# Weight units fetched in pairs: rows of 32 KB, six raw slots and four hi halves

## The chip, the cores and the metric

The kernel runs on the 8 cores of one Trainium2 chip. All cores run the same program, each on 64 of the 512 tokens (core 0 also has the start of the sequence), and nothing is exchanged between them: each reads all the weights for itself. The time is that of the slowest core, in microseconds (us). Before the change it is 764.59 us, the median of 3 runs (764.07 to 766.85).

## The reference

One layer of a decoder block with `D_MODEL` 2048, 512 tokens and float32 throughout. Three sub-layers follow each other, and each ends with an RMSNorm whose result is added to the residual:

```python
h = rmsnorm(x, mix_pre_g)
a_in, b_in, gates = split(h @ w_in)            # w_in: 2048 x 7168
a = a_val * sigmoid(a_gate)                    # branch A: GLU,
a = silu(layernorm(causal_depthwise_conv(a)))  # 31 taps, LayerNorm, swish
y_a = a @ w_a_out                              # 1024 x 2048
y_b = (pooled_mix(b_in, pool_w) * pool_scale) @ w_b_out   # branch B, 1024 x 2048
x = x + rmsnorm((sigmoid(g_a) * y_a + sigmoid(g_b) * y_b) @ w_o, mix_post_g)

up = causal_depthwise_conv(rmsnorm(x, ffn_pre_g) @ w_up)  # 2048 x 11264, 3 taps
x = x + rmsnorm((gelu(u_gate) * u_val) @ w_down, ffn_post_g)   # 5632 x 2048

e = (p @ w_ple) * sigmoid(x @ w_ple_gate)      # 256 x 2048 and 2048 x 2048
x = x + rmsnorm(e, ple_post_g)
```

## The kernel before, in words

A core has few tokens (64 of its own, with halo rows 66 or 96) and all the weights. The tokens are the stationary operand of the matmuls, and the weights stream past them once. They are cut into **units** of 2 MB: 128 partitions by 4096 float32 values, that is 16 KB a partition. The list `UNITS` has them in the order of use: 12 of `w_in` for the conformer and pooling inputs, 8 for the gate of branch B, one of `pool_w` (1 MB), 4 of `w_b_out`, 8 of `w_in` for the gate of branch A, 4 of `w_a_out`, 8 of `w_o`; then for each of 11 FFN blocks two units of `w_up` for the gate, two for the value, and, two blocks behind, two of `w_down`; at last one of `w_ple` and 8 of `w_ple_gate`. In memory each row of a unit has a pad of 1 KB behind it (`ROW`).

SyncE issues all weight transfers from one queue, in that order. Unit `u` goes to slot `u % RAW_SLOTS` of the tile `raw`, of five slots, and is issued (line 354) when TensorE has used both halves of the unit five back (the wait on `halves_used`, line 344). The units of `w_ple_gate` behind the first are cut into pieces of 1 MB, the last into four of 0.5 MB (`PIECES`, issued at line 352), each with a semaphore of its own; the others have one semaphore for each slot (`raw_in`).

Most units are multiplied as a split of float32 into two parts. For each half of a unit (1 MB) ScalarE converts the half into a tile `hi` (`split` of ScalarE, line 637; `HI_SLOTS`, five halves; it waits for the landing, and for TensorE to have used the half that sat in the slot), VectorE subtracts it from `raw` in place and leaves `low` (line 947), and TensorE multiplies both parts: 12 matmuls of 512 columns for a half in `three_pass` (lines 396 and 398), 8 in `packed_half` (line 542), where the two parts of the tokens stand side by side. The last matmul of a half raises `halves_used`. `w_b_out` and `w_ple` are used as they are (lines 414 and 587), with a wait for their landing on TensorE, and so are `pool_w` (line 470) and the first half of `w_ple_gate` (line 604).

Each engine goes through its own list in a fixed order, written out by hand: the work around the splits (GLU, taps, pooling, norms, gates, the FFN's convolution and GELU) stands at set places between the halves. Between `w_o` and `w_up`, and between `w_down` and `w_ple_gate`, there is a norm over the tokens, on which the next matmuls depend: after the last `w_down` half ScalarE copies the sums (line 879), VectorE adds, scales and normalises (lines 1197 to 1214), TensorE transposes (line 421).

Of the kernel before, what the change touches and what calls it, by code (L numbers as in the profile page):

```python
# [26 lines left out]
P = 128  # L27
# [31 lines left out]

ROW = UNIT + 256  # L60
RAW_SLOTS = 5
HI_SLOTS = 5

# [8 lines left out]
U_POOL = len(UNITS)  # L72
UNITS += [("pool_w",)]
U_OUT_B = len(UNITS)
# [20 lines left out]

PLAIN = ("pool_w", "w_b_out", "w_ple")
SPLIT = [(u, h) for u, unit in enumerate(UNITS) for h in range(2) if unit[0] not in PLAIN and (u, h) != (U_GATE, 0)]
SPLIT_NO = {half: n for n, half in enumerate(SPLIT)}


LAST = len(UNITS) - 1
PIECES = {**{u: 2 for u in range(U_GATE + 1, LAST)}, LAST: 4}

# [77 lines left out]
def build(nc, x_rows, columns, consts, p_t, w, gains, out):  # L181
    ctx = ExitStack()
    with ctx:  # L183
# [18 lines left out]
        raw = place("raw", [P, RAW_SLOTS, UNIT], r_raw)  # L202
        low = place("low", [P, RAW_SLOTS, UNIT], r_raw, F32R)
        hi = own("hi", [P, HI_SLOTS, HALF], F32R)

        resid = own("resid", [ROWS, D])
        gain = own("gain", [NEAR, D])
        par = own("par", [P, C_ALL])
# [12 lines left out]

        stage = own("stage", [ROWS, 4, W])
        r_sig = region(D * 4)
        x_squares = place("x_squares", [ROWS, D], r_sig)
        sig_a = place("sig_a", [NEAR, D], r_sig)
        yg = place("yg", [NEAR, D], r_sig)
        fs = place("fs", [OWN, D], r_sig)
# [34 lines left out]
        f_st = own("f_st", [P, LAG + 1, Q, 2, OWN], F32R)  # L262
        pe_rows = own("pe_rows", [OWN, D])
        sg_rows = own("sg_rows", [OWN, W])
# [27 lines left out]

        raw_in = [sem(f"raw_in{s}") for s in range(RAW_SLOTS)]
        x_in = [sem(f"x_in{i}") for i in range(2)]
# [31 lines left out]


        bank_of = lambda t: t % 4
        B_A, B_GATE_B, B_OUT_B, B_GATE_A, B_OUT_A, B_O = 0, 6, 10, 14, 18, 22
# [3 lines left out]
        @body.sync  # L333
        def _(sp):
            for i in range(2):
                part = slice(i * D // 2, (i + 1) * D // 2)
                sp.dma_start(resid[:, part], x_rows[:, part]).then_inc(x_in[i], 16)
            for u, (name, *at) in enumerate(UNITS):

                if u >= RAW_SLOTS:  # L340
                    sp.wait_ge(halves_used, used(u - RAW_SLOTS))
                s, src = u % RAW_SLOTS, w[name]
                if name == "pool_w":
                    sp.dma_start(raw[:, s, 0:HALF], src).then_inc(raw_in[s], 16)
                    continue
                for i in at:
                    src = src[i]
                if u in PIECES:
                    n = UNIT // PIECES[u]
                    for i in range(PIECES[u]):  # L350
                        part = slice(i * n, (i + 1) * n)
                        sp.dma_start(raw[:, s, part], src[:, part]).then_inc(piece_in[u][i], 16)
                    continue
                sp.dma_start(raw[:, s], src[:, 0:UNIT]).then_inc(raw_in[s], 16)
            for n in range(NG):
                sp.wait_ge(y_ready, n + 1)
                sp.dma_start(block(out, n), block(resid, n)[0:OWN]).then_inc(out_done, 16)
            sp.wait_ge(out_done, 16 * NG)
# [15 lines left out]
        def _(pe):  # L374
            def split_half(u, h, products):

                q, steps = SPLIT_NO[u, h], steps_of(u)
                w_hi, w_lo = hi[:, q % HI_SLOTS], low[:, u % RAW_SLOTS, h * HALF:(h + 1) * HALF]
# [31 lines left out]
            def plain_block(u, bank, x_st):  # L410

                pe.wait_ge(raw_in[u % RAW_SLOTS], 16 * (u // RAW_SLOTS + 1))
# [50 lines left out]

            pe.wait_ge(raw_in[U_POOL % RAW_SLOTS], 16 * (U_POOL // RAW_SLOTS + 1))
            pool_w = raw[:, U_POOL % RAW_SLOTS, 0:HALF].rearrange("p (c d) -> p c d", d=PGD)
            for c in range(HC):
                g, d = c // 2, c % 2
                pe.wait_ge(pooled_ready, 1)
                for k in range(2):
                    mm = pe.matmul(ps[:, 6 + c // 4, c % 4 * EXT:(c % 4 + 1) * EXT], pool_w[:, 2 * g + k, d * P:(d + 1) * P],  # L470
                                   pooled[:, 2 * g + k], start=k == 0, stop=k == 1)
                if c % 4 == 3:
                    mm.then_inc(halves_used, 1)
            for n in range(NG):
# [108 lines left out]
            pe.wait_ge(p_in, 16)  # L583
            pe.wait_ge(raw_in[u % RAW_SLOTS], 16 * (u // RAW_SLOTS + 1))
            for k in range(PLE // P):
# [8 lines left out]
            for n in range(NG):  # L594
                pe.wait_ge(pe_ready, n + 1)
                for v in range(2):
                    for h in range(2):
                        if n + v + h == 0:

                            pe.wait_ge(filled, 3)  # L600
                            pe.wait_ge(raw_in[U_GATE % RAW_SLOTS], 16 * (U_GATE // RAW_SLOTS + 1))
# [12 lines left out]
                        packed_half(U_GATE + 2 * n + v, h, lambda k: x3_st[:, k].rearrange("p a t -> p (a t)"), (4 + n,), 8 * v + 4 * h, DC)  # L614
                if n == 1:

                    pe.wait_ge(x3_lo_ready, NG)
                    pe.wait_ge(fg_ready, NG)
                    spread_gain(2, 0, OWN)

        @body.scalar
        def _(act):
            f = nc.scalar.activation

            def split(u, h):

                q, n = SPLIT_NO[u, h], HALF // steps_of(u)
                if q >= HI_SLOTS:

                    before = q - HI_SLOTS  # L630
                    act.wait_ge(halves_used, used(*SPLIT[before]))
                for i in range(steps_of(u)):
                    if u in PIECES:
                        act.wait_ge(piece_in[u][h * steps_of(u) + i], 16)
                    elif (u, h - 1) not in SPLIT_NO:
                        act.wait_ge(raw_in[u % RAW_SLOTS], 16 * (u // RAW_SLOTS + 1))
                    f(hi[:, q % HI_SLOTS, i * n:(i + 1) * n], raw[:, u % RAW_SLOTS, h * HALF + i * n:h * HALF + (i + 1) * n], ACT.Copy).then_inc(hi_ready, 1)  # L637

# [97 lines left out]
            for c in range(HC):  # L736
                act.wait_ge(halves_used, used(U_POOL, c // 4))
                f(mixed[:, c], ps[:, 6 + c // 4, c % 4 * EXT:(c % 4 + 1) * EXT], ACT.Identity, scale=param(C_PSC + c)).then_inc(mixed_ready, 1)
# [199 lines left out]
        def _(dve):  # L938
            op = Count(dve, dve_done)

            def split(u, h):

                q, n = SPLIT_NO[u, h], HALF // steps_of(u)
                for i in range(steps_of(u)):
                    part = slice(h * HALF + i * n, h * HALF + (i + 1) * n)
                    dve.wait_ge(hi_ready, split_count(u, h, i))
                    dve.tensor_tensor(low[:, u % RAW_SLOTS, part], raw[:, u % RAW_SLOTS, part], as_f32(hi[:, q % HI_SLOTS, i * n:(i + 1) * n]),  # L947
                                      ALU.subtract).then_inc(lo_ready, 1)
# [377 lines left out]
```

## Time and profile before

| | |
|---|---|
| Median of 3 runs | 764.59 us (764.07 to 766.85) |
| Profiled execution, its own time | 765.57 us |
| Its span, slowest core (core 6) | 763.8 us (others 758.7 to 763.4) |
| TensorE matmuls busy | 683.8 us (90%) |
| VectorE busy | 635.8 us (83%) |
| ScalarE busy | 571.9 us (75%) |
| DMA | 253.10 MB, mean 331 GB/s, 19,444 packets |
| Weight queue (SyncE's) | 96.5% of 16 engines' span |
| Granted TensorE clock, cores 0 to 7 | 0.963 to 0.979 |

The profile is of one execution on its slowest core; busy times are those of the engines' own work, without waits. A busy TensorE is not at its peak, since the matmuls are pipelined. A wait is named after what ended it. The profiled execution is 0.98 us longer than the median of the runs.

### The profile page before, as it was taken

How to read it: one execution, taken by the hardware profiler on the slowest of the kernel's cores; microseconds unless marked ns; L12 is line 12 of the kernel's file. 1: busy time of each engine (PE TensorE's matmuls, PEld its weight loads, DVE VectorE, ACT ScalarE, POOL GpSimd, SP SyncE). 2: the span in 40 equal slices, each digit the busy share in tenths (PEclk: the TensorE clock that was granted, in tenths of full speed). 3: DMA queues.
4: the chain of work that ended last, by engine and by line, in shares of the span. 5: the costliest groups of instructions: out<-in, count | busy, mean ns of one | idle time of the engine just before them, and what ended most of it. 6: DMA issues, size and time to landing. Idle time of an engine off the chain costs nothing. (4 is left out here: it accounts for less than half of the span.)

```text
span 763.8 us, 7558 instructions; the slowest of 8 cores (758.7 to 763.8 us)
## 1 busy us (share of the span) xinstructions
PE 683.8 (90%) x2820; PEld 406.8 (53%) x2820; DVE 635.8 (83%) x676; ACT 571.9 (75%) x661; POOL 2.5 (0%) x10
## 2 busy tenths in 40 slices
PE   1999999999999998999988979897979797978995
PEld 1665654534545555555655545555545454554663
DVE  2777889689879987889989788888788888887997
ACT  1876999775887867988878676776677776767984
POOL 0000000000000000000000000000000000000000
PEclk9999999999999998999999999999999999999987
DMA  8999999999999999999999999999999999999981
GB/s 257 342 341 336 343 343 336 348 339 348 337 343 346 339 341 348 338 339 340 345 341 338 348 342 342 348 336 342 343 346 341 346 345 342 345 342 340 341 306 33
DMA packets 19444, 253.10 MB, mean 331 GB/s; under 512 B 2228, under 2 KB 2228, under 8 KB 3408
## 3 DMA queue, kind: packets, MB, share of 16 engines
q1 hardware_dynamic: 19120, 251.93, 96.5%
q10 hardware_dynamic: 144, 0.34, 0.2%
q8 instruction: 22, 0.36, 0.2%
q0 software_dynamic: 144, 0.36, 0.2%
q14 instruction: 14, 0.11, 0.0%
HBM read 252.09 MB, written 0.52 MB: 331 GB/s over the span
## 5 line engine op out<-in xcount | busy, mean ns | idle before, releaser
L947 DVE TENSOR_TENSOR low<-raw,hi 128x2048 fp32r<-128x2048 f32 (+1 forms) x229 | 513.9, 2268 | 95.1 <-ACT hi L637 93.9
L637 ACT ACTIVATE hi<-raw 128x2048 fp32r<-128x2048 f32 (+1 forms) x229 | 426.6, 1894 | 90.6 <-DMA raw<-w_up 40.2
L396 PE MATMUL ps<-hi,x_hi 128*66 128x512 f32 x352 | 144.3, 410 | 0.1
L398 PE MATMUL ps<-hi,x_lo 128*66 128x512 f32 x352 | 143.1, 407 | 0.0
L396 PE MATMUL ps<-low,x_hi 128*66 128x512 f32 x352 | 97.0, 398 | 1.7 <-DVE low L947 1.6
L396 PE MATMUL ps<-hi,xg_hi 128*66 128x512 f32 (+1 forms) x224 | 90.4, 404 | 5.2 <-ACT hi L637 5.1
L398 PE MATMUL ps<-hi,xg_lo 128*66 128x512 f32 (+1 forms) x224 | 89.1, 398 | 0.0
L542 PE MATMUL ps<-low,f_st 128*128 128x512 f32 x176 | 54.4, 433 | 31.7 <-DVE low L947 31.4
L396 PEld LDWEIGHTS ps<-low,x_hi 128*66 128x66 f32 x352 | 48.4, 139 | 38.3 <-DVE low L947 5.3
L398 PEld LDWEIGHTS ps<-hi,x_lo 128*66 128x66 f32 x352 | 50.0, 142 | 34.0 <-issue 3.5
L396 PEld LDWEIGHTS ps<-hi,x_hi 128*66 128x66 f32 x352 | 49.8, 141 | 34.2 <-issue 3.2
L396 PE MATMUL ps<-low,xg_hi 128*66 128x512 f32 (+1 forms) x224 | 62.4, 400 | 6.1 <-DVE low L947 5.5
L542 PEld LDWEIGHTS ps<-low,f_st 128*128 128x128 f32 x176 | 31.5, 197 | 51.8 <-DVE low L947 46.9
L542 PE MATMUL ps<-hi,f_st 128*128 128x512 f32 x176 | 51.1, 413 | 5.4 <-ACT hi L637 5.4
L396 PEld LDWEIGHTS ps<-low,xg_hi 128*66 128x66 f32 (+1 forms) x224 | 30.9, 147 | 32.5 <-DVE low L947 17.9
L396 PEld LDWEIGHTS ps<-hi,xg_hi 128*66 128x66 f32 (+1 forms) x224 | 33.4, 149 | 26.8 <-ACT hi L637 7.6
L398 PEld LDWEIGHTS ps<-hi,xg_lo 128*66 128x66 f32 (+1 forms) x224 | 33.4, 149 | 18.0 <-issue 0.3
L716 ACT ACTIVATE product<-a_t,par 128x66 f32<-128x66 f32 x152 | 39.6, 340 | 4.2 <-DVE conv L991 3.8
L542 PEld LDWEIGHTS ps<-hi,f_st 128*128 128x128 f32 x176 | 32.9, 195 | 16.2 <-ACT hi L637 6.8
L414 PE MATMUL ps<-raw,mixed 128*66 128x512 f32 x64 | 27.7, 592 | 1.1 <-issue 1.1
L396 PE MATMUL ps<-hi,m_hi 128*66 128x512 f32 x64 | 25.4, 397 | 0.0
L398 PE MATMUL ps<-hi,m_lo 128*66 128x512 f32 x64 | 25.2, 394 | 0.0
(144 smaller groups left out, 511.4 us busy)
## 6 DMA issues: line engine op xcount, KB each, us to landing
raw<-w_up SPq DMA_DIRECT2D x44, 2048.0 KB, 20.4
raw<-w_in SPq DMA_DIRECT2D x28, 2048.0 KB, 22.0
raw<-w_down SPq DMA_DIRECT2D x22, 2048.0 KB, 20.5
raw<-w_o SPq DMA_DIRECT2D x8, 2048.0 KB, 18.0
raw<-w_ple_gate SPq DMA_DIRECT2D x12, 1024.0 KB, 19.9
raw<-w_b_out SPq DMA_DIRECT2D x4, 2048.0 KB, 18.3
raw<-w_a_out SPq DMA_DIRECT2D x4, 2048.0 KB, 17.8
raw<-w_ple SPq DMA_DIRECT2D x1, 2048.0 KB, 21.1
```

Source lines behind the costliest of these rows:

```text
L396: mm = pe.matmul(o, x_hi[:, first + k, 0:rows], cols, start=is_hi and first + k == 0, stop=not is_hi and first + k == chunks - 1)
L398: pe.matmul(o, x_lo[:, first + k, 0:rows], cols, start=False, stop=False)
L414: mm = pe.matmul(ps[0:NEAR, bank], x_st[:, k, EXT - NEAR:], raw[:, u % RAW_SLOTS, k * W:(k + 1) * W], start=k == 0, stop=k == HC - 1)
L542: mm = pe.matmul(ps[:, banks[b]], x_st(k), part[:, i * W:(i + 1) * W], start=is_hi and k == 0, stop=not is_hi and k == chunks - 1)
L637: f(hi[:, q % HI_SLOTS, i * n:(i + 1) * n], raw[:, u % RAW_SLOTS, h * HALF + i * n:h * HALF + (i + 1) * n], ACT.Copy).then_inc(hi_ready, 1)
L716: f(product[:, n % PRODUCTS, q], a_t[:, c, k:k + NEAR], ACT.Identity, scale=param(C_CAW + k * HC + c)).then_inc(product_ready, 1)
L947: dve.tensor_tensor(low[:, u % RAW_SLOTS, part], raw[:, u % RAW_SLOTS, part], as_f32(hi[:, q % HI_SLOTS, i * n:(i + 1) * n]), ALU.subtract ...
```

## The change

A pair of neighbouring units, `u` and `u + 1` with `u` even, becomes one transfer of 4 MB whose rows are 32 KB in memory (with the same 1 KB of pad behind each) and go into two neighbouring slots. For that there are six slots, so a pair is always in slots 0 and 1, 2 and 3, or 4 and 5. The pair is issued when the second unit of the pair three back is used, and has one semaphore for each pair of slots; whoever reads either unit waits for it (`landed`). Units 0 and 1, `w_ple` and all units of `w_ple_gate` go alone as before, one slot each, six back. To make all pairs fall within one weight, `pool_w` leaves the list of units: it gets a place in a region used before by `x_squares` and after by `sig_a`, goes out just ahead of the first pair of `w_b_out` and has its own two semaphores. The room for the sixth slot comes from `hi` (four halves in place of five) and from two tiles that move onto regions used at other times: `pe_rows` onto `stage`, and `gain` to the region of the FFN's tiles. The wait of ScalarE before it fills a half of `hi` is now for the half four back.

```diff
-ROW = UNIT + 256
-RAW_SLOTS = 5
-HI_SLOTS = 5
+ROW, PAIR_ROW = UNIT + 256, 2 * UNIT + 256
+RAW_SLOTS = 6
+HI_SLOTS = 4
...
-UNITS += [("pool_w",)]
...
+ALONE_IN = (0, 1, U_PLE, U_GATE)
+PAIRS = [u for u in range(2, U_PLE, 2)]
...
+PAIR_COUNT = {u: sum(v % RAW_SLOTS == u % RAW_SLOTS for v in PAIRS[:PAIRS.index(u) + 1]) for u in PAIRS}
...
-        gain = own("gain", [NEAR, D])
...
-        stage = own("stage", [ROWS, 4, W])
+        r_stage = region(4 * W * 4)
+        stage = place("stage", [ROWS, 4, W], r_stage)
+        pe_rows = place("pe_rows", [OWN, D], r_stage)
...
+        pool_w = place("pool_w", [P, HALF], r_sig)
...
-        pe_rows = own("pe_rows", [OWN, D])
+        gain = own("gain", [NEAR, D])
...
+        def landed(eng, u):
+
+            if u in ALONE_IN:
+                eng.wait_ge(alone_in[u], 16)
+            else:
+                eng.wait_ge(pair_in[u % RAW_SLOTS // 2], 16 * PAIR_COUNT[pair_of(u)])
...
+                s = u % RAW_SLOTS
+                if u == U_OUT_B:
+                    sp.wait_ge(total_ready, 1)
+                    sp.dma_start(pool_w[:], w["pool_w"]).then_inc(pool_w_in, 16)
+                if u in PAIRS:
+
+                    if u >= RAW_SLOTS:
+                        sp.wait_ge(halves_used, used(u + 1 - RAW_SLOTS))
+                    i = at[0] // 2 if name in ("w_a_out", "w_b_out", "w_down") else at[0]
+                    sp.dma_start(raw[:, s:s + 2], w[name][i, :, 0:2 * UNIT].rearrange("p (s f) -> p s f", s=2)).then_inc(pair_in[s // 2], 16)
+                    continue
+                if pair_of(u) in PAIRS:
+                    continue
                 if u >= RAW_SLOTS:
                     sp.wait_ge(halves_used, used(u - RAW_SLOTS))
...
-                sp.dma_start(raw[:, s], src[:, 0:UNIT]).then_inc(raw_in[s], 16)
+                sp.dma_start(raw[:, s], src[:, 0:UNIT]).then_inc(alone_in[u], 16)
...
-                        act.wait_ge(raw_in[u % RAW_SLOTS], 16 * (u // RAW_SLOTS + 1))
+                        landed(act, u)
...
+    def in_pairs(a):
+
+        out = np.zeros((a.shape[0] // 2, P, PAIR_ROW), np.float32)
+        out[..., :2 * UNIT] = a.reshape(-1, 2, P, UNIT).transpose(0, 2, 1, 3).reshape(-1, P, 2 * UNIT)
+        return out
```

## Rows read from the trace of the kernel before

**Rows 1.** The page's 40 slices of the span: DMA busy tenths, GB/s moved.

```profile
DMA  8999999999999999999999999999999999999981
GB/s 257 342 341 336 343 343 336 348 339 348 337 343 346 339 341 348 338 339 340 345 341 338 348 342 342 348 336 342 343 346 341 346 345 342 345 342 340 341 306 33
```

**Rows 2.** Stretches of core 6: us, busy us by engine, PEclk, DMA share, GB/s.

```profile
20.00:120.00 100.00, 96.74 (x404) 60.62 (x405) 81.86 (x61) 83.58 (x108) 0.00 (x0) 1.00 1.00 341
550.00:690.00 140.00, 119.30 (x493) 72.63 (x492) 116.16 (x118) 99.61 (x89) 0.32 (x1) 0.98 1.00 344
710.00:730.00 20.00, 18.76 (x69) 13.06 (x70) 18.29 (x15) 17.88 (x20) 0.00 (x0) 0.90 1.00 343
730.00:748.00 18.00, 16.65 (x61) 11.05 (x62) 16.86 (x12) 16.55 (x19) 0.00 (x0) 0.81 0.72 246
```

**Rows 3.** Waits of SyncE's queue, from 20 to 700 us: total us, times, longest.

```profile
SPq L354 <- PE ps L396: 492.4, 83, 22.5
SPq L354 <- PE ps L542: 112.4, 19, 8.8
```

**Rows 4.** DMA issues: count, KB each, median us from issue to landing.

```profile
raw<-w_up SPq DMA_DIRECT2D x44, 2048.0 KB, 20.4
...
raw<-w_ple_gate SPq DMA_DIRECT2D x12, 1024.0 KB, 19.9
...
out<-resid SPq DMA_DIRECT2D x4, 128.0 KB, 2.3
```

**Rows 5.** Weight issues of 269-270, 310-317, 689-692 us: first and last start; landing.

```profile
L354 SPq DMA_DIRECT2D raw<-w_o x1: 327/327/327, 269.2 to 269.2; - x1
...
DMA to landing us min/median/max: 16.9/16.9/16.9
...
L354 SPq DMA_DIRECT2D raw<-w_up x2: 328/328/328, 310.5 to 316.1; - x2
...
DMA to landing us min/median/max: 13.2/13.3/13.4
...
L352 SPq DMA_DIRECT2D raw<-w_ple_gate x2: 327/408/488, 689.0 to 689.4; - x2
...
DMA to landing us min/median/max: 19.7/21.2/22.7
```

**Rows 6.** The page's costliest group: VectorE's subtraction, busy us, mean ns, idle before.

```profile
L947 DVE TENSOR_TENSOR low<-raw,hi 128x2048 fp32r<-128x2048 f32 (+1 forms) x229 | 513.9, 2268 | 95.1 <-ACT hi L637 93.9
```

**Rows 7.** ScalarE's conversions (line 637), whole span: what ended the idle before them.

```profile
  DMA raw<-w_up: 40.2, 23
...
  PE ps L396: 2.5, 2
  DMA raw<-w_ple_gate: 2.2, 4
```

**Rows 8.** Timeline around w_o's last units, TensorE and ScalarE: start, us, instruction.

```profile
285.72 0.39 PE L396 MATMUL ps<-hi,m_hi 128*66 128x512 f32 x1
...
286.51 1.90 ACT L637 ACTIVATE hi<-raw 128x2048 fp32r<-128x2048 f32 x1
```

**Rows 9.** Timeline of the end, ScalarE, VectorE, TensorE: start, us, instruction, idle before.

```profile
688.25 3.71 ACT L637 ACTIVATE hi<-raw 128x2048 fp32r<-128x2048 f32 x2 [3.26 <-DMA raw<-w_down]
...
693.60 3.72 ACT L637 ACTIVATE hi<-raw 128x2048 fp32r<-128x2048 f32 x2 [1.64 <-DMA raw<-w_down]
...
695.54 4.49 DVE L947 TENSOR_TENSOR low<-raw,hi 128x2048 fp32r<-128x2048 f32 x2 [0.86 <-ACT hi L637]
...
700.09 1.20 PE L542 MATMUL ps<-low,f_st 128*128 128x512 f32 x4
...
754.70 0.69 PE L396 MATMUL ps<-low,x_st 128*64 128x512 f32 x2
```

**Rows 10.** TensorE from 701 to 756 us: its waits for `low`; the last one.

```profile
PE ps L542 <- DVE low L947: 1.8, 3, 1.0
...
741.45 0.81 PE L542 MATMUL ps<-low,x_st 128*128 128x512 f32 x2 [1.01 <-DVE low L947]
```

More of the change, by code:

```diff
@@ L93 @@
 UNITS += [("w_ple_gate", n, h) for n in range(NG) for h in range(2)]
-PLAIN = ("pool_w", "w_b_out", "w_ple")
+PLAIN = ("w_b_out", "w_ple")
 SPLIT = [(u, h) for u, unit in enumerate(UNITS) for h in range(2) if unit[0] not in PLAIN and (u, h) != (U_GATE, 0)]
@@ L101, with pair_of @@
 LAST = len(UNITS) - 1
+ALONE_IN = (0, 1, U_PLE, U_GATE)
+PAIRS = [u for u in range(2, U_PLE, 2)]
+assert all(UNITS[u][0] == UNITS[u + 1][0] for u in PAIRS)
+def pair_of(u):
+    return u - u % 2
+PAIR_COUNT = {u: sum(v % RAW_SLOTS == u % RAW_SLOTS for v in PAIRS[:PAIRS.index(u) + 1]) for u in PAIRS}
 PIECES = {**{u: 2 for u in range(U_GATE + 1, LAST)}, LAST: 4}
@@ L202, in build @@
         raw = place("raw", [P, RAW_SLOTS, UNIT], r_raw)
-        low = place("low", [P, RAW_SLOTS, UNIT], r_raw, F32R)
+        low = [place(f"low{s}", [P, UNIT], r_raw + s * UNIT * 4, F32R) for s in range(RAW_SLOTS)]
         hi = own("hi", [P, HI_SLOTS, HALF], F32R)
         resid = own("resid", [ROWS, D])
-        gain = own("gain", [NEAR, D])
         par = own("par", [P, C_ALL])
@@ L290, in build @@
         block = lambda t, n: t[:, n * W:(n + 1) * W]
-        raw_in = [sem(f"raw_in{s}") for s in range(RAW_SLOTS)]
+        pair_in = [sem(f"pair_in{s}") for s in range(0, RAW_SLOTS, 2)]
+        alone_in = {u: sem(f"alone_in{u}") for u in ALONE_IN}
+        pool_w_in, pool_w_used = sem("pool_w_in"), sem("pool_w_used")
         x_in = [sem(f"x_in{i}") for i in range(2)]
@@ L338, in _ @@
             for u, (name, *at) in enumerate(UNITS):
+                s = u % RAW_SLOTS
[10 more added lines that the diff above has]
+                    continue
                 if u >= RAW_SLOTS:
                     sp.wait_ge(halves_used, used(u - RAW_SLOTS))
[L342 to L347, printed above, removed]
+                if name == "w_in":
+                    src = w[name][at[0], :, at[1] * UNIT:(at[1] + 1) * UNIT]
+                else:
+                    src = w[name]
+                    for i in at:
+                        src = src[i]
                 if u in PIECES:
@@ L377, in split_half @@
                 q, steps = SPLIT_NO[u, h], steps_of(u)
-                w_hi, w_lo = hi[:, q % HI_SLOTS], low[:, u % RAW_SLOTS, h * HALF:(h + 1) * HALF]
+                w_hi, w_lo = hi[:, q % HI_SLOTS], low[u % RAW_SLOTS][:, h * HALF:(h + 1) * HALF]
                 for i in range(steps):
@@ L410, in plain_block @@
             def plain_block(u, bank, x_st):
-                pe.wait_ge(raw_in[u % RAW_SLOTS], 16 * (u // RAW_SLOTS + 1))
+                landed(pe, u)
                 for k in range(HC):
@@ L462, in _ @@
                     turn_u(1)
-            pe.wait_ge(raw_in[U_POOL % RAW_SLOTS], 16 * (U_POOL // RAW_SLOTS + 1))
-            pool_w = raw[:, U_POOL % RAW_SLOTS, 0:HALF].rearrange("p (c d) -> p c d", d=PGD)
+            pe.wait_ge(pool_w_in, 16)
+            pool_rows = pool_w[:].rearrange("p (c d) -> p c d", d=PGD)
             for c in range(HC):
@@ L469, in _ @@
                 for k in range(2):
-                    mm = pe.matmul(ps[:, 6 + c // 4, c % 4 * EXT:(c % 4 + 1) * EXT], pool_w[:, 2 * g + k, d * P:(d + 1) * P],
+                    mm = pe.matmul(ps[:, 6 + c // 4, c % 4 * EXT:(c % 4 + 1) * EXT], pool_rows[:, 2 * g + k, d * P:(d + 1) * P],
                                    pooled[:, 2 * g + k], start=k == 0, stop=k == 1)
                 if c % 4 == 3:
-                    mm.then_inc(halves_used, 1)
+                    mm.then_inc(pool_w_used, 1)
             for n in range(NG):
@@ L583, in _ @@
             pe.wait_ge(p_in, 16)
-            pe.wait_ge(raw_in[u % RAW_SLOTS], 16 * (u // RAW_SLOTS + 1))
+            landed(pe, u)
             for k in range(PLE // P):
@@ L600, in _ @@
                             pe.wait_ge(filled, 3)
-                            pe.wait_ge(raw_in[U_GATE % RAW_SLOTS], 16 * (U_GATE // RAW_SLOTS + 1))
+                            landed(pe, U_GATE)
                             pe.wait_ge(x3_f_ready, 1)
@@ L736, in _ @@
             for c in range(HC):
-                act.wait_ge(halves_used, used(U_POOL, c // 4))
+                act.wait_ge(pool_w_used, c // 4 + 1)
                 f(mixed[:, c], ps[:, 6 + c // 4, c % 4 * EXT:(c % 4 + 1) * EXT], ACT.Identity, scale=param(C_PSC + c)).then_inc(mixed_ready, 1)
@@ L946, in split @@
                     dve.wait_ge(hi_ready, split_count(u, h, i))
-                    dve.tensor_tensor(low[:, u % RAW_SLOTS, part], raw[:, u % RAW_SLOTS, part], as_f32(hi[:, q % HI_SLOTS, i * n:(i + 1) * n]),
+                    dve.tensor_tensor(low[u % RAW_SLOTS][:, part], raw[:, u % RAW_SLOTS, part], as_f32(hi[:, q % HI_SLOTS, i * n:(i + 1) * n]),
                                       ALU.subtract).then_inc(lo_ready, 1)
@@ L1297, in columns_first @@
         return np.ascontiguousarray(a).reshape(a.shape[0], a.shape[1], P, UNIT)
-    for name in ("w_in", "w_o", "w_up", "w_ple_gate"):
-        shared[name] = in_rows(columns_first(given[name], 8))
+    def in_pairs(a):
+        out = np.zeros((a.shape[0] // 2, P, PAIR_ROW), np.float32)
+        out[..., :2 * UNIT] = a.reshape(-1, 2, P, UNIT).transpose(0, 2, 1, 3).reshape(-1, P, 2 * UNIT)
+        return out
+    for name in ("w_in", "w_o", "w_up"):
+        shared[name] = in_pairs(columns_first(given[name], 8).reshape(-1, P, UNIT))
+    shared["w_ple_gate"] = in_rows(columns_first(given["w_ple_gate"], 8))
     for name in ("w_a_out", "w_b_out"):
-        shared[name] = in_rows(columns_first(given[name], HC)[:, 0])
-    for name in ("w_down", "w_ple"):
-        a = given[name].reshape(-1, 2, P, D).transpose(0, 2, 1, 3)
-        shared[name] = in_rows(a.reshape(-1, P, UNIT))
+        shared[name] = in_pairs(columns_first(given[name], HC)[:, 0])
+    rows = {name: given[name].reshape(-1, 2, P, D).transpose(0, 2, 1, 3).reshape(-1, P, UNIT) for name in ("w_down", "w_ple")}
+    shared["w_down"], shared["w_ple"] = in_pairs(rows["w_down"]), in_rows(rows["w_ple"])
     a = given["pool_w"].reshape(len(WINDOWS), 2, P, PGD).transpose(2, 0, 1, 3)
```

## The prediction, made before the change was run

> **What bounds the kernel now.** First the page's slices [rows 1]: the DMA digit is 9 from the second slice to the 38th, and the bytes moved stay between 336 and 348 GB/s there. The table of stretches [rows 2] is sharper: a DMA share of 1.00 and 341 to 344 GB/s from 20 to 730 us, whatever the stage, while TensorE is busy 85% (119.30 of 140 us at 550 to 690), VectorE 83% and ScalarE 71%. So the weight stream sets the pace: 2 MB (2.097e6 bytes) at 342 GB/s are 6.13 us a unit, and no engine is needed for all of that time. The waits of SyncE [rows 3] say that the stream never lacks work: its queue spends 492.4 + 112.4 us in waits for TensorE to give a slot back, because the transfers ahead are still moving (the median w_up issue lands 20.4 us later [rows 4], 3.3 units). Then the chain's end: the stream stops at about 747 us (the stretch from 730 to 748 moves 246 GB/s), and from 701 us on the end hangs on a run of compute with little room in it (last part of the next section).
>
> **The change, part by part.**
>
> *Rows of 32 KB, half as many issues.* 54 pairs take the place of 108 issues. SyncE saves 54 x 0.33 us = 18 us of its own, which lies inside its 600 us of waits: nothing. What counts is the rate. Rows of before are 16 KB (2048 KB over 128 partitions); the 12 issues of 1024 KB of w_ple_gate have rows of 8 KB [rows 4]. The first two of them land 19.7 and 22.7 us after issues at 689.0 and 689.4 [rows 5], so the stretch from 710 to 730 us moves rows of 8 KB: 343 GB/s at a share of 1.00, against 341 to 344 with 16 KB [rows 2]. Halving the row costs nothing that can be seen, so I give doubling it nothing. Bounds: the best and worst full slices, 348 and 336 GB/s [rows 1], over the 710 us at full share: 710 x (1 - 342/348) = 12.2 us gained, 710 x (342/336 - 1) = 12.7 us lost. I take 0, the row nearest to it being the 343.
>
> The Trainium skill has two rules here, which pull apart. "SBUF — State Buffer", The DMA setup-cost knee, gives each transfer about 2 us that don't grow with its size, and says to coalesce. By it 54 fewer transfers would be worth 108 us if each paid this in turn; a share of 1.00 with three transfers in flight says that it is hidden. "HBM Reference", Specifications (TRN2), puts a core's share at about 358 GB/s when both cores of a pair stream; the 342 here is 96% of it, and at 358 the 710 us would shrink by an estimated 32 us. By this page the limit sits in the memory, where the length of a row saves nothing.
>
> *Six slots in three pairs.* A pair is issued when both units of the pair three back are used. The first of its units is then issued at the same point as before (five units back), the second one unit sooner, and both can be read only when the whole pair has landed: the first unit is up to 6.1 us late. While the stream leads, this matters only if the queue runs dry. After landing, four halves need 4 x 1.9 us of ScalarE [rows 9] and 4 x 2.27 of VectorE [rows 6], and with the stage's other work TensorE needs 0.85 x 12.3 = 10.5 us of each pair's 12.3 [rows 2]: it fits. The tightest place is the norm before w_up, where TensorE is behind. There the issues at 310.5 and 316.1 us land 13.2 and 13.4 us later [rows 5]. The point of the second (316.1) is where the new pair goes out, behind a pair that lands with the first, at 310.5 + 13.2 = 323.7: 7.6 us of work are left in the queue. The norm itself comes later: w_o's last unit lands at 269.2 + 16.9 = 286.1 [rows 5], and with it the pair; today TensorE starts on the pair's first unit at 285.7, then it has to wait for a conversion that ends at 286.5 + 1.9 = 288.4 [rows 8], so 2.7 us late (bounds 0 and 6.1). A small transfer takes 2.3 us from issue to landing [rows 4]. 7.6 - 2.7 - 2.3 = 2.6 us are left: the stream does not stop. Cost 0; each us beyond would cost a us.
>
> *Four hi halves.* Today ScalarE waits for TensorE to free one 2 times for 229 halves [rows 6], 2.5 us in all [rows 7]. A pair is just four halves, and the first is free about 1.9 + 2.3 + 1.2 = 5.4 us after its conversion begins, before ScalarE is through with four (7.6 us). I take 0; the cover is the stream's wait (40.2 us of ScalarE's waits before conversions are for landings of w_up alone [rows 7]). Without that cover ScalarE would be held to VectorE's pace, 2.27 - 1.9 = 0.4 us a half.
>
> *Pool weights apart.* They go out behind the pair before w_b_out, in the same place of the stream, and their only wait, for a sum of the first 30 us, is long over. w_b_out's first pair lands one unit later; the backlog of that stage hides it. gain and pe_rows change places with no new wait. All 0.
>
> *The end.* Here the pair costs something. The last two w_down units land at 688.2 and 693.5 us: ScalarE converts two halves from each on, VectorE subtracts two in 4.49 us from 695.54 on, TensorE ends at 700.09 + 1.20 = 701.29 [rows 9], and the FFN norm, its transposes and the gate matmuls hang on that. As a pair all four halves start at 693.6: VectorE runs 695.54 + 4 x 2.25 = 704.5, TensorE ends 0.05 + 1.20 later, 705.8: 4.5 us late. What gives this back is slack in the rest: ScalarE's waits for w_ple_gate, 2.2 us [rows 7], and TensorE's waits for VectorE's low parts, 1.8 us in three [rows 10]. TensorE works almost without a pause to 754.70 + 0.69 [rows 9], so at most 1.8 can return: 2.7 to 4.5 us remain. The two shorter waits stand behind a VectorE that is itself as late, the third (1.01 us, at 741.45 [rows 10]) behind ScalarE's waits for landings, which have absorbed about 1 by then. I take 1.0 back, and 3.5 us late.
>
> **Sum.** Start, stream, middle: 0. End: +3.5 us. The profiled execution took 765.57 us (its slowest core's span is 763.8) and would take 769.1; the median of the runs is 764.59, 0.98 lower, which gives 764.59 + 3.5 = 768.1 us.
>
> **Rivals.**
>
> *The longer rows move faster.* With fewer, longer runs the memory would serve the 16 engines better. For it: slices differ by 3%, so there is a rate above the mean to be had [rows 1]. Against it: 8 KB and 16 KB rows move alike, and all stages show one rate [rows 2]. At 348 GB/s: 764.6 - 12.2 + 3.5 = 755.9 us; it becomes faster by over 0.5% from a gain of 1%. The rule of coalescing in "SBUF — State Buffer" of the Trainium skill is on this side.
>
> *The queue runs dry (slower).* Place: after the norm at 300 to 345 us, where two pairs at most stand in the queue. If the norm is late by the whole unit (6.1 us) and compute by the end's 4.5 too, the next pair is issued 10.6 us late against 7.6 - 2.3 = 5.3 of cover, and 5.3 us of the stream are lost for good, as its share is 1.00 ever after: 768.1 + 5.3 = 773.4 us. It decides from a delay of 5.3 us. For it: the shortest landings of the run are there (13.2 against 20.4). Against: TensorE has its own backlog there, so lateness of a landing reaches it only in part.
>
> *The change doesn't do what it says.* The chip takes a row of 32 KB in two pieces of 16 KB, as long as the rows of before. Then the rate stays and the waits change as worked out: the forecast's time. What would differ is only the count of packets.
>
> **How the numbers follow.** The forecast (rate unchanged, end 2.7 to 4.5 us late: 767.3 to 769.1) gets 0.53, with the case of the two pieces in it. The faster rows get 0.26, the dry queue, and with it a rate below 342, 0.21. Half a per cent, 3.8 us, is about what a measurement of this kernel can tell from no change: below 760.8 is faster, above 768.4 slower. The forecast lies at the upper edge of the middle band: of its 0.53, 0.35 fall inside and 0.18 above; 0.01 of the faster rows and 0.02 of the dry queue fall inside as well. Faster 0.25, the same 0.38, slower 0.37. The range reaches from the faster rows at their bound, a little beyond (753), to the lost rate (764.6 + 12.7 = 777, without the end's 3.5 on top). The likeliest case by itself is 767 to 769.
>
> **What would show it.** Rate: the stretches of 20 to 730 us at 341 to 344 GB/s again, with packets about 6,900 fewer (54 pairs x 128). Pair landings: w_up issues that land about 20 to 25 us later, four ScalarE conversions in a row after each wait for a landing, and those waits fewer and longer. End: the last w_down low parts in a run of four from about 695.5, TensorE's ple matmuls at 705.8 in place of 701.2. The prediction is wrong if the GB/s of the middle stretches move by 1%, if a DMA share under 1.00 shows up around 315 to 345 us, or if the tail after the last w_down landing is not longer by 3 to 4 us.

## The result, and the profile after

| | before | after |
|---|---|---|
| Median of 4 runs, in turn on one chip | 765.72 us (764.07 to 768.00) | 775.20 us (771.16, 779.25, 770.02, 779.41) |
| Ratio of after to before | | 1.012, interval 1.0084 to 1.0156 |
| Profiled execution, its own time | 765.57 us | 771.16 us |
| Its span, slowest core | 763.8 us (core 6) | 769.4 us (core 3) |
| Mean span of the 8 cores | 761.3 us | 768.1 us |
| Last `w_down` landing to the copy of the sums | 7.7 us on every core | 12.1 to 13.7 us (seven cores) |

The change is slower by 1.2%. Ratios and their 95% intervals, here and below, leave out executions in which one half of the chip (cores 0 to 3 or 4 to 7, by their median) took over 1% longer than the other at a lower clock, or the whole over 1.5% longer than the kernel's fastest; medians are of all executions. The forecast was 768.1 us, with the largest share of the chances (0.38) on no change. The four runs of after are of two kinds: about 770.6, and 779.3 in which two neighbouring cores (4 and 5 once, 6 and 7 once) end 6 to 10 us behind the rest, with a granted clock of 0.92 to 0.94 where the others have 0.96 to 0.98. The trace is of an execution of the first kind, so what follows explains 5.6 us; the last part of this section comes back to the rest.

The page of after has the slices and the packets that answer to [rows 1]:

```profile
DMA  9999999999999999899999999999999999999981
GB/s 289 346 336 348 340 345 339 345 344 344 338 314 331 352 353 335 276 323 340 339 340 350 332 344 341 350 344 340 349 344 342 344 343 351 338 342 338 339 282 27
DMA packets 11668, 253.10 MB, mean 329 GB/s; under 512 B 1364, under 2 KB 1364, under 8 KB 2544
```

The packets fell from 19,444 to 11,668, so the chip does take a 32 KB row as one piece: 54 x 128 = 6,912 fewer rows, and 864 (54 x 16) fewer packets of under 512 bytes beside them. What is new is the dip in the 17th slice: a digit of 8, and 276 GB/s. (The 12th and 13th slices, 314 and 331 GB/s at a digit of 9, are a smaller loss, about 1 us: 324 GB/s in place of 342 from 210 to 232 us. The trace does not say why.) The stretches of core 3, the first and third to be laid beside [rows 2]. Each line has the us, then the busy us and instructions of TensorE's matmuls, its weight loads, VectorE, ScalarE and GpSimd, then the granted clock, the DMA share and GB/s:

```profile
20.00:120.00 100.00, 93.48 (x386) 59.34 (x385) 76.30 (x56) 78.05 (x101) 0.00 (x0) 0.97 1.00 342
270.00:350.00 80.00, 76.26 (x334) 44.86 (x333) 66.61 (x72) 63.68 (x83) 0.00 (x0) 0.96 0.95 323
550.00:690.00 140.00, 123.97 (x517) 75.75 (x516) 118.94 (x119) 102.64 (x95) 0.31 (x1) 0.96 0.99 344
```

And the middle one in the kernel before, on its core 6:

```profile
270.00:350.00 80.00, 76.91 (x336) 45.23 (x335) 67.32 (x79) 64.21 (x83) 0.00 (x0) 0.96 1.00 342
```

342 and 344 GB/s in the two full stretches, as before; but from 270 to 350 us the share of 1.00 has become 0.95. On all eight cores it is 0.95 to 0.98 there, at 322 to 335 GB/s. SyncE's weight issues from 300 to 321 us on core 3, with first and last start and the landings, show how (they answer to the second issue of [rows 5]):

```profile
L371 SPq DMA_DIRECT2D raw<-w_up x2: 327/328/328, 301.2 to 320.7; - x2
...
DMA to landing us min/median/max: 16.3/18.0/19.7
```

The pair issued at 301.2 us lands 19.7 us later, at 320.9; the next one goes out at 320.7 and lands 16.3 later, at 337.0. Between two landings lie 16.1 us, where 4 MB at 342 GB/s need 12.3: nearly 4 us of the stream are lost. From 317 to 322 us the DMA share is 0.50, 0.39, 0.15, 0 and 0 in the five microseconds. On all eight cores this pair goes out only 0.0 to 2.2 us ahead of the landing before it. The place is the norm between `w_o` and `w_up`. ScalarE there, in the kernel after (start, us, instruction, idle before it and what ended that):

```profile
298.60 3.71 ACT L672 ACTIVATE hi<-raw 128x2048 fp32r<-128x2048 f32 x2 [2.76 <-DMA raw<-w_up]
302.22 0.57 ACT L694 ACTIVATE junk<-ps 66x512 f32<-66x512 f32 x1
```

and in the kernel before:

```profile
293.85 3.72 ACT L637 ACTIVATE hi<-raw 128x2048 fp32r<-128x2048 f32 x2 [2.12 <-DMA raw<-w_up]
297.47 0.57 ACT L659 ACTIVATE junk<-ps 66x512 f32<-66x512 f32 x1
```

The `junk` instruction is the last square of `w_o`'s result, and the norm waits for it. It starts 4.75 us later (302.22 against 297.47). Of that, 0.65 comes from ScalarE's written order: the square stands behind two conversions of the first `w_up` unit, which wait for a landing that is now a pair's. The other 4.1 TensorE brings along: its last matmuls of `w_o` start at 300.04, against 295.94. It got them long before the norm. The last wait of TensorE ahead of the norm that goes back to a landing is for the low part of a `w_in` half. Here it is, with ScalarE's wait for the landing of that unit, in after:

```profile
120.87 1.92 ACT L672 ACTIVATE hi<-raw 128x2048 fp32r<-128x2048 f32 x1 [0.95 <-DMA raw<-w_in]
...
126.63 1.14 PE L431 MATMUL ps<-low,xg_hi 128*66 128x512 f32 x4 [1.41 <-DVE low L982]
```

and in before:

```profile
116.84 1.92 ACT L637 ACTIVATE hi<-raw 128x2048 fp32r<-128x2048 f32 x1 [0.94 <-DMA raw<-w_in]
...
122.61 1.13 PE L396 MATMUL ps<-low,xg_hi 128*66 128x512 f32 x4 [1.41 <-DVE low L947]
```

Both are 4.0 us later. In the `w_in` stage TensorE keeps pace with the stream and takes each unit as it lands; now it takes it when its neighbour has landed too. From there to the norm it has more work than the stream gives. Its waits there come to 4.4 us in after and 4.5 in before. The longest (1.50 us, at 183.58 and at 179.49) is for VectorE, which is then behind with work that itself follows TensorE, and not for a landing. So TensorE carries these 4 us along. On all eight cores the last matmuls of `w_o` start at 300.0 to 301.9, against 293.0 to 296.5.

**The end.** Core 3 of after, ScalarE, VectorE and TensorE (answering to [rows 9]):

```profile
694.21 7.31 ACT L672 ACTIVATE hi<-raw 128x2048 fp32r<-128x2048 f32 x4 [5.42 <-DMA raw<-w_down]
...
696.15 8.90 DVE L982 TENSOR_TENSOR low<-raw,hi 128x2048 fp32r<-128x2048 f32 x4 [3.84 <-ACT hi L672]
...
696.26 1.17 PE L577 MATMUL ps<-hi,f_st 128*128 128x512 f32 x4 [2.71 <-ACT hi L672]
...
700.37 1.91 PE L577 MATMUL ps<-hi,f_st 128*128 128x512 f32 x4
...
706.83 1.08 PE L577 MATMUL ps<-low,f_st 128*128 128x512 f32 x4
...
707.95 2.05 ACT L914 ACTIVATE fs<-ps 64x512 f32<-64x512 f32 x4 [4.91 <-PE ps L577]
...
761.03 0.59 ACT L949 ACTIVATE sg_rows<-ps 64x512 f32<-64x512 f32 x1 [4.80 <-PE ps L431]
```

The last two of these in the kernel before:

```profile
701.33 2.05 ACT L879 ACTIVATE fs<-ps 64x512 f32<-64x512 f32 x4 [2.49 <-PE ps L542]
...
755.43 0.59 ACT L914 ACTIVATE sg_rows<-ps 64x512 f32<-64x512 f32 x1 [4.13 <-PE ps L396]
```

VectorE has its run of four, 8.90 us in place of 4.49: 4.4 more. But TensorE doesn't end with it. It stood idle for 2.71 us; the next four matmuls still take 1.17, but from 698.5 to 704 groups of four take 1.91 (one stands here, at 700.37) where the same four take 1.08 at the end: the granted clock of 698 to 704 us is 0.50, the lower of its two levels. (The kernel before has such groups too, 1.91 us at 694.09 behind a wait of 1.07, but it is back at 1.07 before its last low parts.) At 705.05 VectorE is done, and TensorE's last four start at 706.83, not at once as at the end of [rows 9]: 1.7 us later, or 1.6 more in all, as these four are 0.1 shorter. With the landing, 0.6 later than on before's slowest core (694.2 against 693.6), the copy of the sums starts 6.6 later, and the last gate's 5.6 later (761.03 against 755.43), so 1.0 comes back on the way.

With these terms the sum is 0.6 + 4.4 + 1.6 - 1.0 = 5.6, and 765.57 + 5.6 = 771.2 us, which is the profiled time. This lays the slowest cores beside each other, 3 and 6. In the mean of the seven cores of the table the last landing is 1.9 us later and the way from it to the copy 5.3 us longer, and the spans grow by 7.0. The 779 us executions were not profiled. That they have cores on which the dry stretch of 270 to 350 us grows, because TensorE has a lower clock there, is argued, not shown.

### The profile page after: what moved, and what is told of

The parts are those of the page before. It is cut to its first block and busy times, and to the rows that moved or that the text cites. A ratio compares the mean times of both kernels' runs of the same rounds, so it can differ in the third digit from the quotient of the medians.

```text
span 769.4 us, 7505 instructions; the slowest of 8 cores (766.7 to 769.4 us)
## 1 busy us (share of the span) xinstructions
PE 689.1 (90%) x2820; PEld 411.0 (53%) x2820; DVE 634.2 (82%) x676; ACT 569.2 (74%) x661; POOL 2.5 (0%) x10
## 2 busy tenths in 40 slices
DMA packets 11668, 253.10 MB, mean 329 GB/s; under 512 B 1364, under 2 KB 1364, under 8 KB 2544
```

## Experiments

The theory after this result: **landing and awaiting in pairs** costs the time, at the end and wherever TensorE is the late one, since each unit waits for its neighbour. Rivals: **issuing** in pairs (the first unit of a pair could go out earlier with six slots), the **rows** of 32 KB, and the four **hi** halves. The runs were in three groups, each on another chip than the first, each beside the kernel before. The granted clock was lower on all three: about 0.91 on cores 0 to 3 in the first group and 0.85 on 4 to 7, 0.87 and 0.90 in the second, 0.90 and 0.84 in the third. In the first and third group cores 4 to 7 had the lower clock in every execution but two (of the kernel before, in the third), so there the median of the slowest of cores 0 to 3 is the one to compare.

| group, kernel | median us | against before | slowest of cores 0 to 3 |
|---|---|---|---|
| 1 before | 788.43 | | 772.1 |
| 1 again | 794.43 | +6.0 | 781.1 |
| 1 rows16 | 795.13 | +6.7 | 779.5 |
| 1 units | 780.45 | -8.0 | 764.7 |
| 1 end | 791.98 | +3.6 | 776.7 |
| 2 before | 783.82 | | 782.0 |
| 2 again2 | 791.30 | 1.0092 (1.0073 to 1.0112) | 789.5 |
| 2 split | 781.53 | 0.9981 (0.9955 to 1.0006) | 779.8 |
| 2 units2 | 776.94 | 0.9900 (0.9878 to 0.9922) | 775.2 |
| 2 units5 | 783.79 | 0.9983 (0.9963 to 1.0003) | 782.0 |
| 3 before | 789.39 | | 775.5 |
| 3 before2 | 789.51 | +0.1 | 774.6 |
| 3 halves | 781.56 | -7.8 | 767.2 |
| 3 units3 | 780.92 | -8.5 | 767.3 |
| 3 norms | 791.79 | +2.4 | 778.5 |

**The rows by themselves.** `again` is the changed kernel once more; `rows16` sends each pair as two transfers with rows of 16 KB at the same moment, and everyone still waits for both:

```diff
-sp.dma_start(raw[:, s:s + 2], w[name][i, :, 0:2 * UNIT]...).then_inc(pair_in[s // 2], 16)
+for h in range(2):
+    sp.dma_start(raw[:, s + h], w[name][i, :, h * UNIT:(h + 1) * UNIT]).then_inc(pair_in[s // 2], 16)
```

> The changed kernel once more, beside the others. The runs shown so far fall into two groups, 770.0 and 771.2 us, and 779.3 and 779.4, where in the latter two neighbouring cores (4 and 5, or 6 and 7) end about 10 us after all others with a lower granted clock. Theory A (the rate of the stream is unchanged; a pair that lands as a whole costs about 5 us at the last w_down units and up to 4 us where the queue runs dry after the w_o norm): the lower group is the change's own, 770 to 771, and the upper group belongs to executions, not to the change, so the kernel before shows such executions as well. Theory B (rows of 32 KB disturb the two cores that share a memory): the upper group is the change's own and shows up in about half the executions here and in none of the kernel before.

> Each pair is two transfers with rows of 16 KB, issued back to back into the same two slots, and awaited as a pair as in the changed kernel; nothing else differs. Theory A: the same as the changed kernel, 770 to 771 in its lower group, 341 to 344 GB/s in the stretches with a full queue. Theory B: back to 764 to 768, no execution at 779. Were long rows faster in themselves, it would be slower than the changed kernel.

794.43 (791.88 to 796.45) and 795.13 (792.01 to 796.71) us: no difference. Two stretches of core 1, first of `again`:

```profile
20.00:120.00 100.00, 93.18 (x380) 60.86 (x381) 75.50 (x51) 77.53 (x98) 0.00 (x0) 0.95 1.00 342
450.00:690.00 240.00, 217.05 (x899) 133.06 (x898) 199.51 (x195) 174.72 (x163) 0.00 (x0) 0.94 1.00 343
```

and of `rows16`, which has the 19,444 packets of before:

```profile
20.00:120.00 100.00, 94.81 (x381) 61.44 (x382) 75.52 (x51) 77.29 (x97) 0.00 (x0) 0.93 1.00 339
450.00:690.00 240.00, 216.10 (x892) 131.52 (x891) 199.04 (x195) 172.96 (x162) 0.00 (x0) 0.93 1.00 341
```

At full share core 1 has up to 1% more with the long rows; cores 4 to 7 have 340 to 342 GB/s with them and 342 to 343 without, from 20 to 120 us. The rows are out, as a gain and as a loss. Nor do neighbouring cores need long rows to fall behind: in one execution of `rows16` cores 2 and 3 ended at 792.2 and 794.2 us, 0 and 1 at 777.1 and 779.8, all four at a granted clock of 0.86 to 0.87, and in one of the kernel before, in the second group, 2 and 3 at 786.6 and 788.8, 0 and 1 at 777.5 and 773.1. What makes such executions stays open.

**Landing, issuing, slots.** Three kernels take the pair apart by steps. `split` issues both units together, when the pair could go, but each has its own semaphore and is awaited by itself. `units` (run three times, as `units2` and `units3` too) also issues each unit when its own slot is free, so it has six slots and nothing else of the pairs. `units5` is the same, issued when the unit five back is used: the depth of before, with the change's four hi halves, moved tiles and `pool_w` apart.

```diff
 for h in range(2):
+    if u + h >= RAW_SLOTS:                                    # units; units5: RAW_SLOTS - 1
+        sp.wait_ge(halves_used, used(u + h - RAW_SLOTS))      # units; units5: + 1
+    sp.dma_start(raw[:, s + h], w[name][i, :, h * UNIT:(h + 1) * UNIT]).then_inc(unit_in[s + h], 16)
```

> Six slots, four hi halves, pool weights apart and all moved tiles of the changed kernel, but each unit of a pair is a transfer by itself (rows of 16 KB), issued when its own slot is free and awaited by itself. Theory A: the landing of pairs is all that costs, so 762 to 766, as the kernel before or a little under it (one slot more in the queue). Rival C (four hi halves or the moved tiles cost): 768 or more.

> The changed kernel beside the next three. On the last chip TensorE's granted clock was lower in every execution (0.91 on cores 0 to 3, 0.85 on 4 to 7) and the changed kernel lost 6 us to the kernel before there. Theory A: it is slower than the kernel before again, by 5 to 8 us, on whatever chip.

> Six slots, every unit a transfer by itself, as in the run units, which was 8 us faster than the kernel before where the clock was low. Theory A: the sixth slot helps where the queue of five runs short, so on a chip where the kernel before has a full queue throughout the gain is 0 to 3 us (762 to 766); where it hasn't, 6 to 9 us.

> The run units with the sixth slot taken out of use: a unit is issued when the unit five back is used (it still has six places), with four hi halves and all moved tiles. Theory A: the kernel before again within 1 us. Rival C (four hi halves or the moved tiles cost): slower than the kernel before by 2 us or more, the sixth slot hiding it in units. Rival D (fewer hi halves and moved tiles help): it keeps the gain of units.

> Both units of a pair are issued together, when the second unit of the pair three back is used, as in the changed kernel, but as two transfers with a landing each, awaited singly. If the landing as a pair costs it all: as fast as units. If the late issue of the pair's first slot (a slot that lies empty until its neighbour is free) drains the queue: between units and the changed kernel, with a DMA share under 1.00 left around 300 to 345 us. I expect the landing to be the larger part: within 2 us of units.

In the second group the kernels make a ladder from before to after:

| step | from | to | us, medians | us, by the ratios |
|---|---|---|---|---|
| four hi halves, tiles and pool weights moved | before 783.8 | units5 783.8 | 0.0 | -1.3 |
| sixth slot | units5 783.8 | units2 776.9 | -6.9 | -6.5 |
| units issued in pairs | units2 776.9 | split 781.5 | +4.6 | +6.3 |
| units landing and awaited in pairs | split 781.5 | again2 791.3 | +9.8 | +8.7 |

The last column is worked out from the ratios of the table above, whose intervals reach about 2 us to either side; so the first step is not told from 0, and the other three are, with sizes known to some 3 us. The expectation for `split`, within 2 us of `units2`, missed: issuing in pairs costs as well.

Where each step acts can be read on core 3, whose clock is 0.86 to 0.87 in all four. Of `units5`, `units2`, `split` and `again2` in turn, the stretches of 120 to 200 us, where the `pool_w`, `w_b_out` and gate units are used, and of 270 to 350 us, with the norm:

```profile
120.00:200.00 80.00, 78.92 (x257) 38.63 (x256) 62.26 (x141) 49.67 (x114) 0.00 (x0) 0.82 0.97 321
270.00:350.00 80.00, 77.33 (x310) 45.48 (x309) 64.12 (x68) 59.97 (x77) 0.00 (x0) 0.83 0.89 304
```

```profile
120.00:200.00 80.00, 78.92 (x257) 38.57 (x256) 62.24 (x143) 49.83 (x116) 0.00 (x0) 0.82 1.00 340
270.00:350.00 80.00, 77.10 (x307) 45.22 (x306) 63.38 (x62) 59.01 (x74) 0.00 (x0) 0.83 0.89 304
```

```profile
120.00:200.00 80.00, 78.92 (x264) 39.18 (x263) 63.97 (x143) 51.85 (x119) 0.00 (x0) 0.84 0.97 325
270.00:350.00 80.00, 77.29 (x300) 45.25 (x299) 61.87 (x61) 57.62 (x73) 0.00 (x0) 0.81 0.86 295
```

```profile
120.00:200.00 80.00, 78.79 (x268) 39.13 (x267) 66.40 (x150) 55.35 (x126) 0.00 (x0) 0.86 0.92 313
270.00:350.00 80.00, 77.18 (x298) 44.95 (x296) 63.10 (x61) 58.38 (x73) 0.00 (x0) 0.81 0.88 297
```

At this clock TensorE is busy for 78.9 of the 80 us: it is the late one, slots come free late, and the queue runs dry in every kernel. How dry depends, from 120 to 200 us, on the depth in units: the share is 0.97 with five slots, 1.00 with six, 0.97 with six issued by twos, 0.92 with pairs awaited whole (on all eight cores 0.97 to 1.00, 1.00, 0.97 to 1.00, and 0.90 to 0.95). From 270 to 350 us `split` and `again2` do not differ (0.86 to 0.93 and 0.88 to 0.93). From `split` to `again2` the stream loses 80 x (1 - 313/325) = 3.0 us there. The rest is the end. ScalarE, the last conversion of `w_down` behind a landing and the copy of the sums, in `split`:

```profile
712.54 3.71 ACT L688 ACTIVATE hi<-raw 128x2048 fp32r<-128x2048 f32 x2 [2.61 <-DMA raw<-w_down]
720.27 2.05 ACT L930 ACTIVATE fs<-ps 64x512 f32<-64x512 f32 x4 [2.51 <-PE ps L593]
```

and in `again2`:

```profile
715.37 7.31 ACT L672 ACTIVATE hi<-raw 128x2048 fp32r<-128x2048 f32 x4 [4.90 <-DMA raw<-w_down]
727.84 2.05 ACT L914 ACTIVATE fs<-ps 64x512 f32<-64x512 f32 x4 [3.65 <-PE ps L577]
```

The landing is 2.8 us later, about the stream's 3.0; from landing to copy 12.5 us in place of 7.7, so 4.7 more; of the 7.6 together 6.5 are left in the spans of these two executions (787.8 against 781.3 us), of the 9 to 10 between the kernels. TensorE's lateness at the norm follows the same step: its last `w_o` matmuls start at 315.48, 312.21 and 315.05 us on cores 3, 4 and 6 of `again2`, and at 313.20, 305.46 and 306.72 in `split` (`units2`: 312.85, 302.09, 306.95). `units`, which has no pairs, is faster than both kernels: than the one before by 1.0% in the second group, and by 7.4 us on cores 0 to 3 in the first.

**The end by itself.** `end` is the changed kernel with the last `w_down` pair alone sent and awaited as two units (`MODE` says of each pair whether it goes as in the change or as in `split`):

```diff
-MODE = {u: "one" for u in PAIRS}
+MODE = {u: "split" if u == U_PLE - 2 else "one" for u in PAIRS}
```

> The changed kernel, with only the last pair of w_down as two transfers issued together but awaited one by one. Theory A: the end's delay goes: 3.5 to 5 us less than the changed kernel, 765.5 to 767 in its lower group; the last run of low parts on VectorE starts at the first landing again. Were the delay at the end covered by slack after all, or the dry queue the whole loss: 770 to 771.

2.4 us less than `again` on all cores, 4.4 on cores 0 to 3. ScalarE on core 3, in `again`:

```profile
708.02 7.33 ACT L672 ACTIVATE hi<-raw 128x2048 fp32r<-128x2048 f32 x4 [5.34 <-PE ps L577]
720.15 2.05 ACT L914 ACTIVATE fs<-ps 64x512 f32<-64x512 f32 x4 [3.29 <-PE ps L577]
```

and in `end`:

```profile
705.82 3.72 ACT L688 ACTIVATE hi<-raw 128x2048 fp32r<-128x2048 f32 x2 [1.58 <-DMA raw<-w_down]
714.24 2.05 ACT L930 ACTIVATE fs<-ps 64x512 f32<-64x512 f32 x4 [3.19 <-PE ps L593]
```

12.1 us from the start of the last conversions to the copy, against 8.4: 3.7 us of the loss sit in this one pair, and one split transfer brings them back. The rest of the loss against before (4.6 us on cores 0 to 3) stays.

**The norms, and finer still.** `norms` splits the last `w_o` pair as well as the last `w_down` pair. `halves` goes the other way from `units`: each half of 1 MB is a transfer of its own with rows of 8 KB, issued when its place is free. `before2` is the kernel before once more.

```diff
-MODE = {u: "split" if u == U_PLE - 2 else "one" for u in PAIRS}
+MODE = {u: "split" if u in (U_PLE - 2, U_UP[0][0] - 2) else "one" for u in PAIRS}
```

```diff
+sp.wait_ge(halves_used, used(v - RAW_SLOTS, h))
+sp.dma_start(raw[:, v % RAW_SLOTS, h * HALF:(h + 1) * HALF], w[name][i, :, n * HALF:(n + 1) * HALF]).then_inc(half_in[2 * (v % RAW_SLOTS) + h], 16)
```

> The changed kernel with two pairs of 54, the last of w_o and the last of w_down, as two transfers each, issued together and awaited singly: the two pairs ahead of the norms. Theory A: the end's part (2 to 5 us; end, with w_down alone, gained 2.4) and 1 to 3 us at the w_o norm come back, 4 to 6 us less than the changed kernel, and the DMA share of 270 to 350 us rises by 0.01 to 0.03; the rest of the loss stays, since every pair is late, not only these.

> The way opposite to the change: six slots as in units, but each unit of a pair comes as two transfers of 1 MB (rows of 8 KB), each issued when its own half of the slot is free and awaited by itself. Theory A (what counts is how soon a part can be read and how soon its place is filled again, not the length of a row): as fast as units or up to 4 us faster, more where the granted clock is low; 341 to 344 GB/s wherever the queue is full. If short rows or twice the issues cost something: slower than units.

> The kernel of units beside halves on one chip: 8 us (1%) under the kernel before where the granted clock is about 0.9 or less, 0 to 3 us where it is 0.96 or more.

> The kernel before, for a trace from this chip. Theory A: where the granted clock is low, its DMA share falls under 1.00 at 270 to 350 us too, by less than the changed kernel's (0.88 to 0.93 on the last two chips), as units5 shows (0.89 to 0.92); at a clock of 0.96 it stays at 1.00.

`norms` stands 3.0 us above before on cores 0 to 3, where `again` stood 9.0 and `end` 4.6 above their own: 1.6 better than `end` at most, and between chips. Its DMA share of 270 to 350 us, 0.92 to 0.95 on these cores, is hardly above the 0.92 to 0.93 of `again`. By the reading above that is to be expected: the pairs of `w_in`, which make TensorE late, are still pairs, and so is the first of `w_up`. Neither was split by itself, so the shares of 4.1 and 0.65 us at the norm are read from the trace alone.

In `before2` the DMA share of 270 to 350 us is 0.91 to 0.95 on cores 0 to 3 and 0.88 to 0.91 on 4 to 7: at a low clock the queue of the kernel before runs dry there too, and by about as much as the changed kernel's, not by less as expected.

`halves` and `units3` take the same time (767.2 and 767.3 us on cores 0 to 3), for different reasons. Core 3, `units3`:

```profile
270.00:350.00 80.00, 77.50 (x313) 45.60 (x312) 64.41 (x71) 60.32 (x76) 0.00 (x0) 0.84 0.96 328
...
450.00:690.00 240.00, 222.22 (x916) 142.29 (x914) 207.90 (x204) 179.62 (x162) 0.32 (x1) 0.91 1.00 344
```

and `halves`:

```profile
270.00:350.00 80.00, 77.16 (x310) 45.20 (x309) 64.51 (x71) 60.08 (x77) 0.00 (x0) 0.84 1.00 339
...
450.00:690.00 240.00, 224.51 (x927) 142.84 (x926) 210.01 (x209) 181.13 (x166) 0.32 (x1) 0.91 1.00 339
```

With halves the dry stretch is gone on core 3 (share 1.00 from 270 to 350 us, and 0.99 or more on all of cores 0 to 3), worth 80 x (1 - 328/339) = 2.6 us there; on cores 4 to 7, with the lower clock, it is 0.90 to 0.95 in place of 0.85 to 0.88. But at full share the rate is 339 in place of 344 (338 to 339 in place of 342 to 344 over the eight cores), which costs 240 x (1 - 339/344) = 3.5 us from 450 to 690 alone. The expectation of 341 to 344 GB/s missed. Finer pieces give with one hand and take with the other.

## Why the prediction was right and wrong

- **What bounds the kernel.** Right: the stream's rate at full share is what it was, 342 to 344 GB/s.
- **Rows of 32 KB: 0.** Right (`rows16`), and the case of two pieces is refuted by the packets. The reason given was a little too strong: rows of 8 KB in whole stages, in twice as many transfers, run about 1% below, which the 20 us of [rows 2] didn't show. The Trainium skill's rule of coalescing ("SBUF — State Buffer", The DMA setup-cost knee) gave nothing here: 54 fewer transfers of twice the size left the rate where it was, while halving the size in `halves` lost 1%. The limit in the memory of the Trainium skill's "HBM Reference", Specifications (TRN2), about 358 GB/s a core, holds in the trace as a bound: 342 to 344 GB/s in the full stretches, 96% of it.
- **Four hi halves and the moved tiles: 0.** Right within 2 us, by `units5` on another chip.
- **Six slots in three pairs: 0, the stream does not stop.** Wrong, and this is the step that failed; the prediction's own sign of it, a DMA share under 1.00 around 315 to 345 us, is there. The place was right (300 to 345 us), and so was the form of the sum, cover minus lateness minus start; each term was off. The lateness was taken to be 2.7 us, by a TensorE that waits at the norm for one conversion; it was 4.6 (issue at 320.7 in place of 316.1), nearly all of it gathered in the `w_in` stage, which the prediction had passed over because the backlog later on hides every wait. A backlog hides a wait; it doesn't return the time. The pair ahead landed at 320.9, not 323.7, so of 7.6 us of cover 7.6 - 4.6 - 2.8 = 0.2 were left, where the prediction had 4.9 (0.0 to 2.2 on the eight cores; core by core, the issue stands 4.1 to 9.0 us behind the kernel before). And the pair that then met an all but empty queue took 16.3 us where its bytes need 12.3: 4.0 us for starting, in place of 2.3 from a small transfer. That last term is the least sure: on three other cores that had 0.6 us of cover or less it is 1.7 to 3.4. The rival of the dry queue had the mechanism, with 0.21.
- **What that zero hid.** It was two effects, neither of them zero at the clock of the second group: the sixth slot alone saves about 7 us, and the pairs cost 14 to 15 (5 to 6 for issuing, 9 to 10 for landing). On the first chip, at 0.97, the queue of before had a share of 0.99 or 1.00 on every core from 270 to 350 us, so there was nothing for a sixth slot to fill in the middle; `units` was not run there.
- **The end: +3.5.** The mechanism was right, with VectorE's run of four (8.90 us against 9.0 forecast) and the 1.0 given back. The size was off: +5.0 (4.4 + 1.6 - 1.0), because the sum let TensorE keep its pace, and for some 5 us behind its waits it ran at the low clock.
- **The queue's losses do not add up one to one.** Working out what the stretches moved, after is 3.9 us behind before at 345 us, and its last `w_down` landing is only 0.6 later on the slowest core (1.9 on the mean of seven cores). "Each us beyond would cost a us" was too simple; what absorbs the rest the trace does not settle.
- **The sum.** 3.5 forecast, 5.6 in the profiled execution, 9.5 between the medians. The range held the median; the side with the largest chance, no change, was wrong. Luck has a part in it: the range reached to 777 for a lost rate, which did not come, two of the four executions lie above it, and what makes those two is open.

## What to carry to other kernels

This stream at full share gained nothing from rows of 32 KB in place of 16, but whoever waits for a transfer waits for its last byte, and its slots come free together: count depth in pieces that are awaited and freed by themselves, not in bytes. Time that an engine loses in a stage where the stream paces it is carried, through all the stages where it is itself the late one, to the next joint; look there for what the queue has left. And a zero that is the sum of a gain and a loss is to be priced as both: `units`, which keeps the sixth slot without the pairs, is faster than either kernel on the three chips it ran on, all with a low clock.

## What the runs showed of the hardware

- The same kernel got a TensorE clock of 0.96 to 0.98 on the first chip and 0.84 to 0.91 on three others: 764.6 us became 784 to 789. Which engine is late at the norm, and so what a slot is worth, changes with it.
- At full DMA share (450 to 690 us) 8 cores moved 338 to 339 GB/s each with 1 MB transfers (`halves`: rows of 8 KB, 34,998 packets), 340 to 344 with 2 MB (`rows16`, `units3`, `before2`: 16 KB) and 341 to 345 with 4 MB (`again`: 32 KB, 11,668 packets).
- Behind an idle stretch of 2.71 us and one of 1.06, groups of four matmuls of 512 columns took 1.91 us in place of 1.08, for some 5 us on end, at a granted clock of 0.50.
- A 4 MB transfer that met an all but empty queue took 1.7 to 4.0 us longer than its bytes at the full rate (four cores of after, with 0.0 to 0.6 us left of the transfer ahead).
